# A two-block transformer step on one core: one more ordinary column pair before the four-quarter products, later placed copies, and token differences on VectorE

### Which function is being tuned?

```python
def swiglu(x, w_in, w_out):                 # x 512x1024, w_in 1024x5632, w_out 2816x1024
    a, b = jnp.split(x @ w_in, 2, axis=-1)
    return (jax.nn.silu(a) * b) @ w_out
...
for i in range(DEPTH_2):                    # 2
    h = h + FFN_RES * swiglu(rmsnorm(h, g_ff1[i]), w_ff1_in[i], w_ff1_out[i])
    h = h + hybrid_mixer(rmsnorm(h, g_mix[i]), ...)
    h = h + FFN_RES * swiglu(rmsnorm(h, g_ff2[i]), w_ff2_in[i], w_ff2_out[i])
    gate = jax.nn.sigmoid(rmsnorm(h, g_ple[i]) @ w_ple_gate[i])
    h = h + gate * (p[i] @ w_ple_proj[i])
```

### What does the change do?

Three pairs of pieces instead of two are ordinary, so each feed-forward has 16 four-quarter pieces instead of 18. The token chunks are placed four half-products apart instead of two. The four differences of a chunk are formed by VectorE instead of GpSimd. Only the first four-quarter piece has its weight sums formed by GpSimd in HALF; the second, too, uses SUMS on VectorE. ScalarE's high parts of the feed-forward activations (`quarters_b` on ScalarE) are emitted after the first `keep` of the next piece, or before the next ordinary products.

```diff
@@ mixed_tokens
-            r.scaled, r.mixed, r.hi, r.lo = count(s_mu), count(s_zero), count(s_muhi), count(s_mulo)
+            r.scaled, r.mixed, r.hi, r.lo = count(s_mu), count(s_od), count(s_muhi), count(s_mulo)
...
-            later.append([5 + 2 * c, mix])
-            later.append([8 + 2 * c, lambda: emit("mix_in", r, "DVE")])
+            later.append([5 + 4 * c, mix])
+            later.append([9 + 4 * c, lambda: emit("mix_in", r, "DVE")])
@@ fast
-        F.T = SUMS[at][n % 2] if n >= 2 else HALF[n].rearrange("p (a b) n -> p a (b n)", a=4)
+        F.T = SUMS[at][n % 2] if n else HALF[0].rearrange("p (a b) n -> p a (b n)", a=4)
...
-        F.sums_after = [built[2 + n]] if n < 2 else [first] if n < 4 else []
-        if n < 2:
+        F.sums_after = [built[2]] if n == 0 else [first] if n < 3 else []
+        if n == 0:
             emit("weights_mix", F, "POOL")
...
         keep(0, m, F.X, G and G.Y.rel)
+        if last_lows:
+            emit("quarters_b", last_lows[0], "ACT")
         prod(A, 1, F.Y, four(1), True, [])
@@ swiglu
-                        emit("quarters_b", F)
+                        emit("quarters_b", F, "DVE")
                         last_lows.append(F)
...
-                if j >= 2:
+                if j >= 3:
...
             if last_lows:
+                emit("quarters_b", last_lows[0], "ACT")
                 emit("quarters_lo", last_lows.pop())
@@ the plan's order
-                if p.mixed and p is p.F.units[0] and p.F.n >= 2:
+                if p.mixed and p is p.F.units[0] and p.F.n:
                     STEPS.append(("weights_mix", p.F, "DVE"))
@@ weights_mix, on VectorE and on GpSimd
-            if F.n >= 4:
+            if F.n >= 3:
                 v.wait_ge(*F.back.units[2].lo)
@@ halves_mix: from GpSimd to VectorE
+        def halves_mix(r):
+            h = [r.H[:, x, :] for x in range(8)]
+            v.wait_ge(*r.scaled)
+            v.tensor_tensor(h[3], h[4], h[0], ALU.subtract).then_inc(v_own, 1)
+            own.n += 1
+            v.tensor_tensor(h[6], h[5], h[4], ALU.subtract).then_inc(v_own, 1)
+            own.n += 1
+            v.wait_ge(v_own, own.n - 1)
+            v.tensor_tensor(h[2], h[5], h[3], ALU.subtract).then_inc(v_own, 1)
+            own.n += 1
+            v.wait_ge(v_own, own.n)
+            v.tensor_tensor(h[7], h[1], h[2], ALU.subtract).then_inc(s_od, 1)
```

More of the change, by code:

```diff
@@ L3474, in weights_mix @@
             v.tensor_tensor(t[3], q(0, 1), t[0], ALU.subtract).then_inc(s_zero, 1)
-        does = {"c_column": halves_of_one, "weights_mix": weights_mix, "split": split, "mix_split": mix_split, "halves_in": halves_in, "mix_in": mix_in,
+        def halves_mix(r):
[10 more added lines that the diff above has]
+            v.tensor_tensor(h[7], h[1], h[2], ALU.subtract).then_inc(s_od, 1)
+        does = {"c_column": halves_of_one, "halves_mix": halves_mix, "weights_mix": weights_mix, "split": split, "mix_split": mix_split, "halves_in": halves_in, "mix_in": mix_in,
                 "add_y": add_y, "add_kept": add_kept, "add_z": add_z, "quarters_b": quarters_b, "quarters_lo": quarters_lo, "mod_row": mod_row, "mod_col": mod_col, "square": square,
@@ L3541, in inv_scale @@
             g.tensor_tensor(KE[:, J.dd, 4 * J.q:4 * J.q + 4, :, :], tokens(KTK), by_chunk(ed), ALU.mult).then_inc(ig[J.a], 1)
[L3543 to L3554, removed]
         def weights_mix(F):
@@ L3582, in conv_pad @@
                 g.wait_ge(*set_[1])
-        does = {"c_column": c_zero, "halves_mix": halves_mix, "weights_mix": weights_mix, "zeros": zeros, "inv_l": inv_l, "inv_a": inv_a,
+        does = {"c_column": c_zero, "weights_mix": weights_mix, "zeros": zeros, "inv_l": inv_l, "inv_a": inv_a,
                 "inv_scale": inv_scale, "conv_pad": conv_pad}
```

### What does the profiler show before the change?

The page is one execution under the profiler, slowest core; times in us unless marked ns, Lnnn a source line. Parts: engine busy times, 40 slices in busy tenths (PEclk is TensorE's granted clock), DMA queues, the critical chain, the costliest instruction groups (busy, mean ns, idle before and its releaser), DMA issues.

```text
span 3242.0 us, 49984 instructions
## 1 busy us (share of the span) xinstructions
PE 3047.6 (94%) x20410; PEld 2569.4 (79%) x20410; DVE 2089.7 (64%) x2970; ACT 1412.2 (44%) x2216; POOL 182.7 (6%) x169
## 2 busy tenths in 40 slices
PE   7999999999997999999988999979999999979998
PEld 5777856788877989877868989768898778768896
DVE  5467564434456657778666757766677876666676
ACT  4433253323334435365534435443444474443453
POOL 0012300000012000000021000020000000020000
PEclk9999999999998999999998999989999999989999
DMA  6100145323322233221323223322323212222332
GB/s 256 35 30 29 36 136 176 114 94 98 97 72 91 79 104 106 97 72 62 101 65 98 85 93 110 117 68 94 107 93 102 85 55 91 85 85 79 104 100 96
DMA packets 83651, 299.75 MB, mean 92 GB/s; under 512 B 9824, under 2 KB 11232, under 8 KB 81504
## 3 DMA queue, kind: packets, MB, share of 16 engines
q1 hardware_dynamic: 83424, 296.55, 27.5%
HBM read 290.23 MB, written 6.29 MB: 91 GB/s over the span
## 4 chain that ended last, share of the span: by engine, by line
PE 79%; DVE 8%; ACT 5%; issue 5%; POOL 3%; DMA 0%; ACTq 0%; DVEq 0%; SPq 0%; POOLq 0%
PE PS L2103 48%; PE PS L2122 19%; PE PS L2218 3%; ACT SPL L2533 1%; ACT SPL L2523 1%; PE PS L2468 1%; POOL HALF L3546 1%; DVE HALF L2895 1%; PE PS L2452 1%; PE PS L2423 1%; PE PS L2134 1%; DVE SPL L2883 1%; DVE SM L3257 1%; PE PS L2411 1%; DVE R L2967 1%
## 5 line engine op out<-in xcount | busy, mean ns | idle before, releaser
L2103 PE MATMUL PS<-HS,SPL 128*128 128x512 f32 x4296 | 1016.8, 395 | 15.8 <-DVE SPL L2883 7.3
L2103 PEld LDWEIGHTS PS<-HS,SPL 128*128 128x128 f32 x4296 | 799.4, 188 | 206.8 <-issue 24.1
L2122 PE MATMUL PS<-MIX,SPL 128*128 128x256 f32 x6048 | 749.6, 287 | 112.2 <-issue 55.0
L2122 PEld LDWEIGHTS PS<-MIX,SPL 128*128 128x128 f32 x6048 | 742.7, 196 | 121.4 <-issue 121.2
L2103 PE MATMUL PS<-FF,SPL 128*128 128x512 f32 x2880 | 655.6, 389 | 0.0
L2883 DVE TENSOR_TENSOR SPL<-RAW,SPL 128x1024 fp32r<-128x1024 f32 (+1 forms) x339 | 403.4, 1195 | 355.1 <-ACT SPL L2523 352.2
L2103 PEld LDWEIGHTS PS<-FF,SPL 128*128 128x128 f32 x2880 | 540.0, 188 | 111.3
L2523 ACT ACTIVATE SPL<-RAW 128x1024 fp32r<-128x1024 f32 (+1 forms) x339 | 347.5, 1031 | 479.0 <-PE PS L2103 452.9
L2887 DVE TENSOR_TENSOR SPL<-SUMS,SPL 128x1024 fp32r<-128x1024 f32 x128 | 156.4, 1222 | 59.3 <-ACT SPL L2533 59.3
L2533 ACT ACTIVATE SPL<-SUMS 128x1024 fp32r<-128x1024 f32 x128 | 135.2, 1056 | 129.2 <-PE PS L2103 70.1
L2887 DVE TENSOR_TENSOR SPL<-RAW,SPL 128x1024 fp32r<-128x1024 f32 (+1 forms) x144 | 137.6, 956 | 82.8 <-ACT SPL L2533 82.8
(11 more groups left out here) (343 smaller groups left out, 3112.0 us busy)
## 6 DMA issues: line engine op xcount, KB each, us to landing
RAW<-in_w_ff_in SPq DMA_DIRECT2D x176, 512.0 KB, 3.7
RAW<-in_w_in SPq DMA_DIRECT2D x88, 512.0 KB, 3.6
RAW<-in_w_ff_out SPq DMA_DIRECT2D x80, 512.0 KB, 3.8
RAW<-in_w_ff SPq DMA_DIRECT2D x64, 512.0 KB, 3.5
MW<-in_w_mod SPq DMA_DIRECT2D x32, 512.0 KB, 3.9
RAW<-in_w_out SPq DMA_DIRECT2D x24, 512.0 KB, 3.8
MW<-in_w_mod SPq DMA_DIRECT2D x8, 1024.0 KB, 19.3
RAW<-in_w_ple_gate SPq DMA_DIRECT2D x16, 512.0 KB, 3.7
```

Source lines behind the costliest of these rows:

```text
L2103: m = pe.matmul(o, w[x][:, r.kp + k, rows], r.T[:, r.k0 + k, y, 0:r.cols], start=r.start and k == 0 and (x, y) == (0, 0), stop=r.stop and ...
L2122: m = pe.matmul(o, SPL[:, p.at, x, p.cols(r.half, c)], r.T(c, y), start=r.start and c == 0 and (x, y) == (0, 0), stop=c == 3 and (x, y) == ...
```

### What were the times without the change?

| | |
|---|---|
| measured, median of 3 | 3243.12 us (3242.96 to 3244.13) |
| the profiled execution's own time, its span | 3243.74 us, 3242.0 us |
| TensorE matmul busy | 3047.6 us, 94% |
| VectorE / ScalarE / GpSimd busy | 2089.7 us, 64% / 1412.2 us, 44% / 182.7 us, 6% |
| mean granted TensorE clock | 0.98 |

### Faster or slower?

Faster: a run takes 1.5% less time than it did.

The changed kernel takes 3193.01 us (median of 4, 3190.02 to 3195.99) against 3243.04 us (median of 4, 3242.23 to 3244.13): ratio 0.9846, with a 95% interval from 0.9828 to 0.9863. It is faster by 50 us; 91 had been forecast. The profiled execution took 3194.89 us, its span is 3192.8 us.

What follows compares the result with a forecast made beforehand. TensorE was taken to bound the kernel wherever operands come in time, which they don't at the four feed-forward openings. Terms -73 + 12 - 11 - 25 + 6 = -91 gave about 3152 us, range 3132 to 3180.

Steps and rivals of the forecast that it cites:

- -73 us: Four feed-forward openings: 24 half-products, last low parts at the 21st, remove TensorE's 73.3 us wait before first four-quarter products.
- 12 given back in bubbles: Ordinary half-products of each feed-forward: VectorE nearly full, so 3 us of TensorE bubbles per feed-forward, +12 us.
- 5.2 + 5 us for four half-products of 11 us: VectorE in the opening: a chunk costs about 5.2 us, splits and evictions about 5 more, within four half-products' 11 us.
- GpSimd's differences coming late: First opening before the change: GpSimd starts the last chunk's differences at 972.87, VectorE's low parts end at 985.48; TensorE idles 18.3 us.
- +6 us: Eight pieces go from 84 narrow to 48 wide matmuls, 10.2 to 10.9 us each: a price of 6 us.
- 1.6 us a chunk: Four differences of a token chunk on VectorE, estimated at 0.4 us each.
- The clock (-11): Four-quarter pieces behind the four openings: without the long idle time, the loss to the 0.82 granted clock goes, -11 us.
- The 2.9: Clock loss per opening: two pieces took 26.6 us, 3.3 a wait, against 20.4 at the steady rate: 2.9 us.
- TensorE's waits for KEPT copies (-25): 33.6 us in 28 waits; FF high parts placed after the first keep, and fewer such passages, take 25 us.

### Why was the prediction wrong?

**Direction right, size wrong.** Faster was right. 3152 us was forecast with a range of 3132 to 3180; the kernel took 3193.

**The step that failed: that 24 half-products instead of 16, with the last low parts placed at the 21st, take away the wait in front of the first four-quarter product (-73 us, with 12 given back in bubbles).** The waits were 73.3 us before and are 72.9 after, and the bubbles didn't come either: the idle time in front of the ordinary products fell from 15.8 to 9.7 us. The step took the place of an instruction in the plan, counted in TensorE's half-products, for the time at which it runs. In the opening VectorE and ScalarE run behind TensorE on their own time: from the moment the norm factor is ready to the first four-quarter product, 71.3 us, VectorE never waits for TensorE. Its load was put at 5.2 + 5 us for four half-products of 11 us, and that sum of busy times was about right (31.9 us busy between 940.0 and 985.9, in which it got through twelve half-products' share: 10.6 for four). What was left out is its standing: 20.5 us of the 71.3 for ScalarE. Scaling starts at 940.73, 956.76, 969.95 and 985.99, so four half-products take the two queues 13.2 to 16.0 us, and TensorE 11. The delay didn't reach the splits of the ordinary pieces (TensorE's waits for them are 2.8 us in all, 7.3 before); it came out whole in front of the first four-quarter product.

Standing was already part of the wait in the kernel before, where the forecast had read the first opening as GpSimd's differences coming late. They ended at 977.30 and ScalarE's copy of the chunk at 979.22, but VectorE's low parts began only at 983.33: ahead of them in its queue was a split of the weight sums that GpSimd forms, for which VectorE had stood 5.05 us.

```profile
977.34 1.88 ACT L2538 ACTIVATE MIX<-HALF 128x1024 fp32r<-128x1024 f32 x3 [7.12 <-POOL HALF L3554]
...
981.08 1.06 ACT L2533 ACTIVATE SPL<-HALF 128x1024 fp32r<-128x1024 f32 x1 [0.82 <-POOL HALF L3570]
982.16 1.25 DVE L2887 TENSOR_TENSOR SPL<-HALF,SPL 128x1024 fp32r<-128x1024 f32 x1 [5.05 <-ACT SPL L2533]
```

With two pairs, the old spacing and the differences on VectorE the same split still holds the low parts back from 970.1, when the copy ends, to 976.4.

**The main cause of the measured outcome is the new placing of the token chunks, four half-products apart instead of two, with the low parts four behind instead of three.** It gave back 44 of the 97 us that the other parts gained. With the placing alone put back, the kernel took 3148.8 us and the four opening waits 16.5 us; with the new one, 3193.0 us and 72.9 us. The trace shows two things that it costs. First, with four apart nothing stands in VectorE's queue between the differences and the next split, and the split's high part stands on ScalarE behind the 1.89 us mixing copy, which itself waits for the differences: 2.90 us of standing per chunk, four times an opening. With two apart the low parts of the chunk before (2.16 us) fill that time for the chunks in the middle and 0.83 us is left; in the first opening VectorE stands 8.9 us at its splits and not 17.0. Moving only ScalarE's copy two half-products later, spacing kept at four, gave 3142.2 us, 29.0 us of opening waits and 6.5 us of standing at splits. Second, four apart puts the last chunk's scaling and differences beside GpSimd's weight sums: 0.42 us operations took up to 1.48. Keeping the two apart by a wait gave 3178.3 us, 15 less. Both edits act on the same queue and their gains aren't to be added. Whether the distance or the order of low parts and differences does the harm wasn't tried apart.

**The third pair.** It does what was expected of it, once the queues aren't held up: with two pairs and the chunks two apart the kernel took 3180.2 us, with three pairs 3148.8, and the opening waits went from 51.9 to 16.5. Eight pieces in wide matmuls instead of narrow ones were priced at +6 us, and that was right: matmul busy time went +87.4 for the 384 wide ones and -94.2 for the 672 narrow ones, which would be 81.7 at 121.6 ns each. The other 12.5 us go with waits and restarts; with the later high parts alone 5.9 went (749.6 to 743.7).

**The differences moved to VectorE.** Their size, 1.6 us a chunk, is right: four operations of 0.42 us. In the kernel before, GpSimd took 4.4 us for the last chunk's (972.87 to 977.30), but beside VectorE's low parts of the chunk before, from 972.71 on. Putting them on VectorE together with the second piece's weight sums, at two pairs and the old spacing, took 23.0 us of opening waits in four, about 6 an opening, and 38.7 us of the time. Two splits that stand behind the mixing copy show where this comes from in the first opening: they waited 5.92 and 4.30 us for ScalarE before, 2.90 and 0.83 after, 6.5 us less. What each of the two moves is worth alone wasn't measured.

The Trainium skill, VectorE: DVE Perf Modes, section on the TRN2 errata, gives (N + 151) / 0.96 ns for a float32 tensor-tensor addition and has checked it at N = 512 and 2048; an estimate worked out from it for N = 256 is 0.424 us. The trace agrees, with 0.42 us for these subtractions.

**The clock (-11).** The forecast was that without the long idle time TensorE's clock stays up behind the openings, worth 2.9 us each. The wait stayed, and still a good part came, some 8 us. The 2.9 was itself read too low, from a window with 162 matmuls. Before, the first 192 four-quarter matmuls of the first opening took 4.39 + 22.78 = 27.17 us of busy time, against 23.27 for 192 later on:

```profile
985.58 4.39 PE L2122 MATMUL PS<-MIX,SPL 128*128 128x256 f32 x24 [18.34 <-issue]
993.27 22.78 PE L2122 MATMUL PS<-MIX,SPL 128*128 128x256 f32 x168 [3.31 <-ACT KEPT L2545]
...
1078.89 23.27 PE L2122 MATMUL PS<-MIX,SPL 128*128 128x256 f32 x192 [0.88 <-DVE XT L3288]
```

That is 3.9 us lost, 15.8 in the four openings. In the changed kernel the first 168 took 23.07, 22.31, 21.96 and 22.34 us, against 20.39 for 168 in a later stretch of the kernel before: 8.1 us lost in four. The granted clock behind the first opening is 0.87 where it was 0.82. What differs is the second wait of 2.3 to 3.3 us, for a KEPT copy behind the first 24 matmuls, which the changed kernel doesn't have. That it is the reason is argued and not shown. A shorter long wait gave little: with three pairs and the chunks two apart it was 4.0 to 4.3 us, and the four stretches lost 7.1 us.

**TensorE's waits for KEPT copies (-25).** Right in mechanism, too small: all 33.6 us went. The later high parts alone, in the kernel before, took out 22.6 us of them and 27 us of the time (3218.95 against 3245.6). The 11.0 left stand behind the openings; with the work moved to VectorE as well 7.6 are left, with the third pair none.

In sum: -27 for the later high parts, -39 for the work moved to VectorE, -31 for the third pair, +44 for the new placing of the chunks: -53, against the -50 measured. The medians of the kernel before that these runs were timed beside differ by up to 2.6 us.

### What carries over to other kernels?

When a change moves work by the place at which it is emitted, follow the two queues that do it and not the engine that counts the places: list, for each engine, what stands in front of the next instruction that another engine needs, and add the standing to the busy time. An operation whose input has only just been asked of another engine is a bad neighbour for one that a third waits for; put independent work between the two, or emit the follower later. If a wait in front of an engine doesn't fall when it gets 22 us more work ahead of it, the queues behind it have grown by as much.

### What did the runs show of the hardware?

GpSimd and VectorE slowed each other where VectorE's operation has both inputs in SBUF: 128x256 differences took 0.42 us alone and 1.39 to 1.51 beside GpSimd, and GpSimd's 128x512 sums took 1.27 us alone (two pairs) and 1.32 to 1.73 beside VectorE's scaling and differences. An eviction with one input in PSUM took 0.68 us beside GpSimd (at 986.54 in the kernel before), as it does alone. In the run with two pairs and the chunks two apart, where the sums come behind the last differences and beside an operation that reads PSUM or in a gap of VectorE, every difference took 0.42 to 0.43:

```profile
970.30 1.27 POOL L3568 TENSOR_TENSOR HALF<-RAW 128x512 f32<-128x512 f32 x1 [584.01 <-DVE MIX L2907]
...
971.53 1.27 POOL L3570 TENSOR_TENSOR HALF<-RAW 128x512 f32<-128x512 f32 x1
```

The Trainium skill, SBUF — State Buffer, section Who interferes with whom, says that a VectorE instruction with two SBUF inputs contends with a GpSimd instruction that reads SBUF, and calls the ports that they share an exclusive lock. The trace agrees: in the changed kernel's first opening each of the three slowed differences ended 0.27 to 0.28 us after the GpSimd sum beside it (989.85 behind 989.57, 991.25 behind 990.98, 992.65 behind 992.37), and GpSimd was slowed as well.

The clock behind an opening, by windows (us, busy PE, PEld, DVE, ACT, POOL, PEclk). Changed kernel, 18 us wait and the pieces behind it:

```profile
989.90:1007.90 18.00, 0.00 (x0) 0.00 (x0) 12.67 (x16) 6.58 (x9) 2.39 (x2) 0.60 0.00 0
1007.90:1011.00 3.10, 3.04 (x14) 3.07 (x15) 1.94 (x3) 1.25 (x3) 0.00 (x0) 0.50 0.00 0
1011.00:1031.00 20.00, 20.00 (x157) 20.00 (x156) 11.72 (x17) 10.73 (x18) 0.00 (x0) 0.92 0.44 136
```

After 18 us of idling the engine resumes at 0.50, the level of 1.2 GHz. Busy time of the first 168 four-quarter matmuls behind each of the four openings, which take 20.39 us in a later stretch:

| kernel | wait, us | 168 matmuls, us | lost in four |
|---|---|---|---|
| changed | 18.14 to 18.26 | 23.07, 22.31, 21.96, 22.34 | 8.1 |
| mixing copy later | 7.06 to 7.45 | 22.34, 21.81, 22.30, 21.77 | 6.7 |
| three pairs, chunks two apart | 4.01 to 4.33 | 21.86, 22.49, 21.87, 22.45 | 7.1 |

So a wait of 4 us cost nearly as much clock as one of 18 us, 1.8 us an opening against 2.0; in that kernel TensorE also waits up to 3.3 us for a split shortly before. One opening alone misleads: the first went from 23.07 to 21.86 us, the second from 22.31 to 22.49.
